# Two norms between phases, and the last one: weights of the first panel, the batches of a sum and the places of the reads

## The chip, the cores and the metric

The kernel runs on one core of one Trainium2 chip. The metric is device time in microseconds (us) of one execution, as the median of several runs. The engines are named as the profile names them: PE (matrix product), PEld (its weight loads), DVE (vector), ACT (activation), POOL, and SP, which here issues the loads and stores. The profile's times count from the start of its span.

## The reference

One inference step of a two-layer decoder for 512 prompt tokens and 8 sample tokens (NT = 520 columns), model width 1024. Layer 0 is a state-space (S5) layer, layer 1 an attention (FoX) layer; both also attend to 256 memory tokens, and both end in a causal convolutional feed-forward network (up projection to 2 x 2816, gated, down projection). Every part stands between two root-mean-square norms:

```
def rmsnorm(x, g):
    xf = x.astype(F32)
    y = xf * lax.rsqrt(jnp.mean(xf * xf, axis=-1, keepdims=True) + EPS)
    return y.astype(x.dtype) * g
```

The residual stream is `x = x + rmsnorm(part(rmsnorm(x, g_pre)), g_post)`. All is float32.

## The kernel before

Activations lie transposed: 1024 features are KD = 8 tiles of 128 partitions, and the 520 tokens are the columns, in two halves (`HALF`: 0 to 264 and 264 to 520). A float32 product is made of three faster ones: weights and activations are split into a rounded high part and a low rest (`w_hi`, `w_lo`, `x_hi`, `x_lo`), and PE adds hi x hi, hi x lo and lo x hi. A phase (win, wout, up, down, kv) is a row of panels of 128 output features. For each panel SP loads `raw[slot]`, ACT makes `w_hi[slot]` (L2200), DVE (L1237) or POOL (L975) makes `w_lo[slot]`, and PE runs the product into two PSUM banks `big[2*slot]` and `big[2*slot+1]`; slot is the panel's number modulo 2. ACT may write `w_hi` of panel q only when panel q-2, the last user of that slot, is done.

Between the phases stand three places of one form: wout of layer 0 into up of layer 0 (from about 305 us of the span), down of layer 0 into win of layer 1 (from about 710 us), and wout of layer 1 into up of layer 1 (from about 1078 us). At each the last part's output is normed, added to x, and x is split and normed again for the next phase. The order of each engine's instructions there is written out by hand:

- PE, `last_pair`: the two last panels (6 and 7), first half of the columns before the second. Beside them PE forms the mean squares of the first half (`post_stats`, L2777: 24 small products) and spreads the reciprocal roots over all partitions (`spread_row`, L2790: 8 products).
- DVE, `post_norm`: the loop over i = 0 to 17 takes steps of half and tile. Step i scales y (L1788), adds it to x for step i-1 (L1799) and makes `x_lo` for step i-2 (L1299). In between it copies the second halves of panels 6 and 7 out of PSUM (L1826), makes `w_lo` of the next phase's panels 0, 1 and 2 (L1237), and takes reciprocals of the roots (L1257). At i = 8 it waits for PE's spread of the second half's factors.
- ACT, `run_to_norm` and `post`: step i makes `x_hi` (L2260) and the square of x (L2551); in between the squares of the last panels (L2518), `w_hi` of the next panels, the roots (L2242), and copies of the finished factor rows (L2248, `copy_row`).
- PE, `first_pair`: the next phase's panels 0 and 1, in 16 blocks each of three products (L2836), one block of panel 0 as soon as its `x_lo` is there, panel 1 LAG = 4 blocks behind. `add(n, k)` (L2888) adds a tile's squares to the mean squares of the new norm, 4 small products of two passes each, one `add` per step. `spin` (L2844) are idle products that write a bank nobody reads, 4, 4, 2 and 2 of them before steps 0 to 3.

The third panel of the next phase goes into slot 0, so it waits for DVE to read panel 0 out of PSUM, and that reading needs the new norm's factor row `rstd`. In up that is L1882 and L1883, in win1 L2000 and L2002.

After down of layer 1 there is no next phase: DVE makes the last x, PE turns it back (ten tiles of up to 4 transposes, L2919, in order `TURNED_OUT`) through four `misc` banks that are used in turn, ACT copies each (L2677) and SP stores it. The bank of the last factors, `("ms", "d1", 1)`, is the one that the fourth tile wants; DVE gives it back at the end of its loop.

Of the kernel before, what the change touches and what calls it, by code (L numbers as in the profile page):

```python
# [20 lines left out]
F32 = mybir.dt.float32  # L21
# [7 lines left out]
P = 128  # L29
# [133 lines left out]
ROW = 72  # L163
# [45 lines left out]
SPLITS_KV = 6 * KD + 3 * KS  # L209
LAST_READ = 2  # L210
ACT_CHUNKS = 4
KV_HI = 4
RECIP_1, ROOT_1, HI_NEXT, ROOT_PRE, RECIP_PRE, ROWS_PRE = 6, 4, 2, 11, 13, 14
LO_FIRST, LO_NEXT, LAST_READ_END = 1, 5, 5
LAG, SPUN = 4, (4, 4, 2, 2)
K_FIRST = (2, 3)
K_BEFORE_LO = (3, 4, 6, 8, 10, 12, 14, 16, 18, 20, 22, 24)
K_BEHIND = K_BEFORE_LO[2:] + (26, 28)
# [99 lines left out]
def program(nc, I, O):  # L318
# [4 lines left out]
    with ctx:  # L323
# [152 lines left out]
        sg = a("sg", [P, NT])  # L476
        crows = yc
        a = Arena(free, top)
        ytok = [a(f"ytok{c}", [P, D]) for c in range(5)]
# [127 lines left out]
        def stat_row(job):  # L607

            return bank(job)[:, ROW:ROW + HALF[job[2]][1] - HALF[job[2]][0]]

# [600 lines left out]
        def _(dve):  # L1211
# [30 lines left out]
            def reciprocal_half(name, n):  # L1242
# [5 lines left out]
                tell(V.reciprocal(rstd[:, c0:c1], sd[:, c0:c1]), s_("rstd_ready"), nstd[0])  # L1248

            ncol = [0]  # L1250

# [516 lines left out]
            def post_norm(ph, add, name, l, stat_name, nxt, nl):  # L1768
# [3 lines left out]
                read_half(ph, 7, 0, add)  # L1772
                sync()
                last_read = LAST_READ if nxt is not None else LAST_READ_END
                reciprocal_cols(0)
# [4 lines left out]
                for i in range(2 * KD + 2):  # L1780
                    if i == (RECIP_1 if nxt is not None else KD):
                        reciprocal_cols(1)
                    if i == KD:
                        row_spread(first + 1)
                    if i < 2 * KD:
                        n, k = steps[i]
                        c = slice(*HALF[n])
                        tell(V.scalar_tensor_tensor(y[:, k, c], y[:, k, c], gain(name, k, l),  # L1788
                                                    stat_row(("ms", stats, n)), ALU.mult, ALU.mult),
                             s_("y_scaled"), done + i + 1)  # L1790
                    if i == 0:
                        read_half(ph, 6, 1, add)
                    if 1 <= i <= 2 * KD:
                        n, k = steps[i - 1]
                        c = slice(*HALF[n])
                        dve.wait_ge(s_("y_scaled"), done + i)
                        if k == KD - 1:
                            dve.sem_inc(place(("ms", stats, n))[2], 1)
                        tell(V.tensor_tensor(x[:, k, c], x[:, k, c], y[:, k, c], ALU.add), s_("x_updated"), done + i)  # L1799
                    if nxt is not None and i >= 2:  # L1800
                        n, k = steps[i - 2]
                        c = slice(*HALF[n])
                        split_lo(k, x[:, k, c], gain(nxt, k, nl), c)
                    if nxt is not None and i == LO_FIRST:
                        lo(PH[ph][2] + 8)
                    elif nxt is not None and i == LO_NEXT:
                        lo(PH[ph][2] + 9)
                    if i == last_read:
                        read_half(ph, 7, 1, add)
                        sync()  # L1810
                    if nxt is not None and i == RECIP_PRE:
                        reciprocal_cols(0)
                if nxt is not None:
                    reciprocal_cols(1)
                    lo(PH[ph][2] + 10)
                    rows_read(stat_name[1])

# [36 lines left out]
            def ffn(l):  # L1854
                for f in range(2):
# [3 lines left out]
                    if f == 0:  # L1859
                        for s in range(2):  # L1860
                            do(V.memset(uc[s][:, 0:2], 0.0))
                        sync()
                        step0 = own.n
                    done = 22 * l + 11 * f
                    with dve.Fori(0, KH) as it:
# [115 lines left out]
            def k_scores(upto):  # L1981
# [7 lines left out]
                done[0] = upto  # L1989

            for m in range(8):
                q = PH["win1"][2] + m
# [191 lines left out]
        def _(act):  # L2184
# [5 lines left out]
            def hi(kb, half_c, it=None):  # L2190
# [7 lines left out]
                if it is not None or q >= 2:  # L2198
                    act.wait_ge(panel_done, q - 1)
                A.activation(w_hi[slot][:, 0:kb, :], raw[slot][:, 0:kb, :], ACT.Copy).then_inc(hi_made, 1)  # L2200

            def run(name, work=None, ahead=True, started=True, rounded=2, last=True):
# [317 lines left out]
            def run_to_norm(ph, name, started=True):  # L2520
# [15 lines left out]
                act.wait_ge(s_("sq_used"), n0 + 8)  # L2536
                square_half(ph, 6, 0)
                square_half(ph, 7, 0)
                root_cols(name, 0)
                if (ph, name) != ("down11", "d1"):  # L2540
                    hi(PH[nxt][0], base + n)
                square_half(ph, 6, 1)

            def post(ph, stats, name, nxt, nl):

                kb, n, base, after = PH[ph]
                for i, (half, k) in by_half():
                    c = slice(*HALF[half])
                    act.wait_ge(s_("x_updated"), 2 * KD * ny[0] + i + 1)
                    split_hi(k, x[:, k, c], gain(nxt, k, nl), c)  # L2550
                    A.activation(y[:, k, c], x[:, k, c], ACT.Square).then_inc(s_("xsq_made"), 1)  # L2551
                    if i == LAST_READ:
                        square_half(ph, 7, 1)
# [6 lines left out]
                    if i == ROWS_PRE:  # L2560
                        copy_row(name, 0, ncol[0])
                root_cols(name, 1)
                hi(KD, base + n + 2)
                copy_row(name, 1, ncol[0])
# [107 lines left out]
            square_half("down11", 7, 1)  # L2672
            root_cols("d1", 1)
            for c, a_ in TURNED_OUT:
                n = P if c < 4 else NB
# [7 lines left out]
        def _(pe):  # L2683
# [98 lines left out]
            def spread_row(name, n):  # L2782

                i, o = nrow[0], bank(("ms", name, n))
                nrow[0] += 1
# [3 lines left out]
                for r, _, at in bands:  # L2789
                    ins = pe.matmul(o[:, ROW + at:ROW + at + w], ident[:, r.start:r.start + 1].to_broadcast([P, P]),  # L2790
                                    recip, start=True, stop=True)
# [32 lines left out]
            def first_pair(base, name, before):  # L2824
# [7 lines left out]
                def block(p_, s):  # L2832
                    slot, (b_, k) = (base + p_) % 2, divmod(s, KD)
                    c0, c1 = HALF[b_]
                    for n_, (w, r) in enumerate(((w_hi, x_hi), (w_hi, x_lo), (w_lo, x_hi))):
                        ins = pe.matmul(big[2 * slot + b_][:, 0:c1 - c0], w[slot][:, k, :], r[:, k, c0:c1],  # L2836
                                        start=(k == 0 and n_ == 0), stop=(k == KD - 1 and n_ == 2))
# [9 lines left out]
                for s in range(2 * KD):  # L2847
# [6 lines left out]
                    if s >= LAG:  # L2854
                        block(1, s - LAG)
                    x_split(s)
                    if s == 2 * KD - 1:
                        add(*divmod(s - 1, KD))
                        add(*divmod(s, KD))
                    block(0, s)  # L2860
                    if s == LAST_READ:
                        post_stats(before, 1)
                        add(0, 0)
                    if LAST_READ <= s < 2 * KD - 1:
                        add(*divmod(s - 1, KD))
                    if s == LAG:
# [672 lines left out]
```

## Time and profile before

| | |
|---|---|
| median of 3 runs | 1514.69 us (1514.21 to 1515.41) |
| the profiled execution | 1512.6 us |
| its span | 1510.6 us |
| PE busy | 1417.3 us (94%) |
| DVE busy | 958.8 us (63%) |
| ACT busy | 577.0 us (38%) |
| POOL busy | 626.4 us (41%) |

The span is what the profile covers; the execution's own time is 2.0 us more. Busy shares are means over all stages. A row of the timeline gives start, duration, engine, line, operation, tiles, and in brackets how long the engine stood idle before and what ended that. Durations of successive instructions on one engine overlap by a little, so a row's distance to the next start is what it costs the engine.

### The profile page before, as it was taken

How to read it: one execution, taken by the hardware profiler on the slowest of the kernel's cores; microseconds unless marked ns; L12 is line 12 of the kernel's file. 1: busy time of each engine (PE TensorE's matmuls, PEld its weight loads, DVE VectorE, ACT ScalarE, POOL GpSimd, SP SyncE). 2: the span in 40 equal slices, each digit the busy share in tenths (PEclk: the TensorE clock that was granted, in tenths of full speed). 3: DMA queues.
4: the chain of work that ended last, by engine and by line, in shares of the span. 5: the costliest groups of instructions: out<-in, count | busy, mean ns of one | idle time of the engine just before them, and what ended most of it. 6: DMA issues, size and time to landing. Idle time of an engine off the chain costs nothing.

```text
span 1510.6 us, 33769 instructions
## 1 busy us (share of the span) xinstructions
PE 1417.3 (94%) x12713; PEld 1313.0 (87%) x12713; DVE 958.8 (63%) x1661; ACT 577.0 (38%) x1025; POOL 626.4 (41%) x417
## 2 busy tenths in 40 slices
PE   6986868999999999999999989999999999999997
PEld 6985658989999999999889966557989999999997
DVE  5769966576773177764757788653677761476745
ACT  4544454354342134322434135432453421243323
POOL 1586322304443344442269878302214444334430
PEclk9997889999999999999999999999999999999999
DMA  5354464213333223332236669994212332232321
GB/s 173 113 121 80 69 161 126 84 46 98 91 105 99 75 83 97 96 91 76 81 107 190 203 190 310 314 332 150 84 57 83 97 101 80 84 97 83 105 83 63
DMA packets 289087, 180.55 MB, mean 120 GB/s; under 512 B 54248, under 2 KB 274572, under 8 KB 288924
## 3 DMA queue, kind: packets, MB, share of 16 engines
q1 hardware_dynamic: 288412, 179.07, 40.9%
q8 instruction: 66, 1.08, 0.3%
q10 hardware_dynamic: 576, 0.13, 0.1%
q14 instruction: 33, 0.27, 0.1%
HBM read 167.10 MB, written 10.63 MB: 118 GB/s over the span
## 4 chain that ended last, share of the span: by engine, by line
PE 76%; DVE 13%; issue 3%; ACT 3%; DMA 2%; SPq 1%; POOL 1%; DVEq 0%; ACTq 0%; POOLq 0%
PE big L2723 58%; PE big L2805 3%; PE misc L2919 2%; PE big L2836 2%; DVE tmp L1309 2%; PE misc L3418 1%; DVE cp L1309 1%; SPq L623 1%; DVE w_lo L1237 1%; PE misc L2790 1%; ACT w_hi L2200 1%; PE big L3117 1%; DVE sc L1986 1%; PE misc L3151 1%; DVE ast L1535 1%
## 5 line engine op out<-in xcount | busy, mean ns | idle before, releaser
L975 POOL TENSOR_TENSOR w_lo<-raw,w_hi 128x1024 fp32r<-128x1024 f32 (+2 forms) x150 | 386.3, 2576 | 705.0 <-ACT w_hi L2200 473.3
L2200 ACT ACTIVATE w_hi<-raw 128x1024 fp32r<-128x1024 f32 (+2 forms) x179 | 198.5, 1109 | 581.0 <-PE big L2723 536.9
L2723 PE MATMUL big<-x_hi,w_hi 128*128 128x264 f32 x1984 | 406.0, 286 | 8.6 <-DVE qs L2002 1.7
L2723 PE MATMUL big<-x_hi,w_lo 128*128 128x264 f32 x1984 | 400.2, 283 | 0.0
L2723 PE MATMUL big<-x_lo,w_hi 128*128 128x264 f32 x1984 | 398.2, 282 | 0.0
L2723 PEld LDWEIGHTS big<-x_hi,w_hi 128*128 128x128 f32 x1984 | 305.2, 188 | 13.6 <-issue 4.1
L2723 PEld LDWEIGHTS big<-x_lo,w_hi 128*128 128x128 f32 x1984 | 305.0, 188 | 0.0
L2723 PEld LDWEIGHTS big<-x_hi,w_lo 128*128 128x128 f32 x1984 | 304.7, 188 | 0.0
L1887 DVE SCALAR_TENSOR_TENSOR yc<-uc,convw,yc 128x512 f32<-128x512 f32 x88 | 136.8, 1554 | 113.2 <-ACT yc L2580 113.2
L2723 PE MATMUL big<-h_hi,w_hi 128*128 128x264 f32 x616 | 125.1, 284 | 6.3 <-DVE h_lo L1902 6.3
L2723 PE MATMUL big<-h_hi,w_lo 128*128 128x264 f32 x616 | 124.0, 282 | 0.0
L2723 PE MATMUL big<-h_lo,w_hi 128*128 128x264 f32 x616 | 123.9, 282 | 0.0
L2723 PEld LDWEIGHTS big<-h_hi,w_hi 128*128 128x128 f32 x616 | 94.1, 188 | 7.3 <-DVE h_lo L1902 7.1
L2723 PEld LDWEIGHTS big<-h_lo,w_hi 128*128 128x128 f32 x616 | 94.4, 188 | 0.0
L2723 PEld LDWEIGHTS big<-h_hi,w_lo 128*128 128x128 f32 x616 | 94.4, 188 | 0.0
L1119 POOL TENSOR_TENSOR areas<-areas,qb 128x768 f32<-128x768 f32 x41 | 74.9, 1840 | 11.0 <-DMA areas<-in_cache_k 10.4
L1915 DVE COPY y<-big 128x264 f32 (+1 forms) x32 | 12.2, 423 | 102.6 <-PE big L2723 102.6
L1892 DVE SCALAR_TENSOR_TENSOR yc<-uc,convw,yc 128x512 f32<-128x512 f32 x88 | 66.1, 751 | 12.7 <-DVE yc L1890 0.2
L2580 ACT ACTIVATE yc<-uc,convw 128x520 f32<-128x520 f32 x88 | 72.3, 821 | 1.1
L1230 DVE TENSOR_TENSOR sumsq<-sumsq,sq 128x520 f32<-128x520 f32 x20 | 49.4, 2468 | 11.7 <-ACT sq L2532 9.9
L2260 ACT ACTIVATE x_hi<-x,gains 128x264 fp32r<-128x264 f32 (+2 forms) x64 | 35.4, 561 | 29.9 <-DVE x L1799 22.0
L1237 DVE TENSOR_TENSOR w_lo<-raw,w_hi 128x1024 fp32r<-128x1024 f32 (+1 forms) x29 | 36.5, 1260 | 15.4 <-ACT w_hi L2200 13.7
(439 smaller groups left out, 2301.2 us busy)
## 6 DMA issues: line engine op xcount, KB each, us to landing
raw<-in_w_up SPq DMA_DIRECT2D x88, 512.0 KB, 3.9
raw<-in_w_down SPq DMA_DIRECT2D x32, 704.0 KB, 4.7
areas<-in_cache_k SPq DMA_DIRECT2D x41, 384.0 KB, 4.2
areas<-in_cache_v SPq DMA_DIRECT2D x41, 384.0 KB, 4.4
raw<-in_w_in SPq DMA_DIRECT2D x16, 512.0 KB, 4.4
raw<-in_w_out SPq DMA_DIRECT2D x16, 512.0 KB, 4.3
raw<-in_w_kv SPq DMA_DIRECT2D x12, 512.0 KB, 4.3
spare<-in_cache_k SPq DMA_DIRECT2D x12, 384.0 KB, 4.4
```

Source lines behind the costliest of these rows:

```text
L975: pool.tensor_tensor(w_lo[slot][:, 0:kb, :], raw[slot][:, 0:kb, :], w_hi[slot][:, 0:kb, :].bitcast(F32), ALU.subtract).then_inc(lo_made, 1)
L1119: own.tell(pool.tensor_tensor(p, p, qb[b % 2][:].rearrange("p (a d) -> p a d", a=2), ALU.mult), s_("k_product"), n + 1)
L1230: ins = V.tensor_tensor(sumsq[:], sumsq[:], sq[:, m % 2, :], ALU.add)
L1237: V.tensor_tensor(w_lo[slot][:, 0:kb, :], raw[slot][:, 0:kb, :], w_hi[slot][:, 0:kb, :].bitcast(F32), ALU.subtract).then_inc(lo_made, 1)
L1309: do(V.tensor_tensor(o, a_, b_, op))
L1887: st(V.scalar_tensor_tensor(yy[:, 0:T], uu[:, 1:1 + T], w_[1], yy[:, 0:T], ALU.mult, ALU.add))
L1892: st(V.scalar_tensor_tensor(yy[:, 0:T], uu[:, 0:T], w_[0], yy[:, 0:T], ALU.mult, ALU.add))
L2200: A.activation(w_hi[slot][:, 0:kb, :], raw[slot][:, 0:kb, :], ACT.Copy).then_inc(hi_made, 1)
L2260: ins = A.activation(o, src, ACT.Copy, scale=1.0 if g is None else g)
L2580: A.activation(yy[:], uu[:, 2:2 + NT], ACT.Identity, bias=convw[:, 1 - l, bass.ds(it + (f * KH + half * KF + 132), 1)], scale=convw[:, 1 - ...
L2723: ins = pe.matmul(big[2 * slot + b_][:, 0:c1 - c0], w[slot][:, k, :], r[:, c0:c1], start=(k == 0 and n_ == 0), stop=(k == kb - 1 and n_ == 2))
L2805: return pe.matmul(big[2 * slot + b_][:, 0:c1 - c0], w[slot][:, k, :], r[:, c0:c1], start=(k == 0 and n_ == 0), stop=(k == kb - 1 and n_ = ...
```

## The change

Seven edits, all at the three places between phases and at the last norm:

1. Panel 0 of the next phase gets weight buffers of its own, `first_hi` and `first_lo`. ACT fills the one between the squares of panels 6 and 7 (`hi_first`), DVE the other before the first reciprocal (`lo_first`). The block code reads them for panel 0.
2. `w_hi` of the third panel is made at step 8 of ACT's loop (`hi_third`) instead of behind the last root.
3. The second halves of panels 6 and 7 are read at i = 2 and i = 4 (they were at i = 0 and 2), `w_lo` of panel 1 at i = 6 (5), its `w_hi` at step 4 (2), the root and reciprocal of the second half at 5 and 7 (4 and 6), and its statistics at step 3 (2).
4. Panel 1 runs 5 blocks behind panel 0 (4), so the two `spread_row` tied to LAG come one step later. The spins are 0, 0, 0, 2 and 2 instead of 4, 4, 2 and 2.
5. The squares are added in four batches, behind blocks 3, 8 and 12 and ahead of block 15 (3, 5, 4 and 4 tiles), instead of one or two a step.
6. DVE waits for the copied factor rows (`rows_read`) behind two small memsets of the feed-forward phase instead of ahead of them.
7. At the last norm the second half's factors are spread into `big[2 * slot]` of down's panel 6, and ACT gives the misc bank back right behind the root.

```diff
-LAST_READ = 2
+LAST_READ = 4
-RECIP_1, ROOT_1, HI_NEXT, ROOT_PRE, RECIP_PRE, ROWS_PRE = 6, 4, 2, 11, 13, 14
-LO_FIRST, LO_NEXT, LAST_READ_END = 1, 5, 5
-LAG, SPUN = 4, (4, 4, 2, 2)
+RECIP_1, ROOT_1, HI_NEXT, ROOT_PRE, RECIP_PRE, ROWS_PRE, HI_THIRD = 7, 5, 4, 11, 13, 14, 8
+LO_NEXT, LAST_READ_END = 6, 5
+LAG, SPUN = 5, (0, 0, 0, 2, 2)
+READ_SIXTH = 2
+STATS_1, SUMMED = 3, {3: (0, 1, 2), 8: (3, 4, 5, 6, 7), 12: (8, 9, 10, 11), 15: (12, 13, 14, 15)}
...
         def stat_row(job):
-            return bank(job)[:, ROW:ROW + HALF[job[2]][1] - HALF[job[2]][0]]
+            o = big[2 * (PH["down11"][2] % 2)] if job == ("ms", "d1", 1) else bank(job)
+            return o[:, ROW:ROW + HALF[job[2]][1] - HALF[job[2]][0]]
...
+            def lo_first(q):
+                dve.wait_ge(hi_made, q + 1)
+                V.tensor_tensor(first_lo[:], raw[q % 2][:, 0:KD, :], first_hi[:].bitcast(F32),
+                                ALU.subtract).then_inc(lo_made, 1)
...
                 read_half(ph, 7, 0, add)
                 sync()
+                if nxt is not None:
+                    lo_first(PH[ph][2] + 8)
...
-                        if k == KD - 1:
+                        if k == KD - 1 and (nxt is not None or n == 0):
                             dve.sem_inc(place(("ms", stats, n))[2], 1)
...
                     lo(PH[ph][2] + 10)
-                    rows_read(stat_name[1])
...
+            def hi_first(q):
+                act.wait_ge(raw_loaded[q % 2], (q // 2 + 1) * 16)
+                A.activation(first_hi[:], raw[q % 2][:, 0:KD, :], ACT.Copy).then_inc(hi_made, 1)
+
+            def hi_third(q):
+                slot = q % 2
+                act.wait_ge(raw_loaded[slot], (q // 2 + 1) * 16)
+                act.wait_ge(panel_done, q - 3)
+                A.activation(w_hi[slot][:, 0:KD, :], raw[slot][:, 0:KD, :], ACT.Copy).then_inc(hi_made, 1)
...
                 square_half(ph, 6, 0)
+                if (ph, name) != ("down11", "d1"):
+                    hi_first(base + n)
                 square_half(ph, 7, 0)
                 root_cols(name, 0)
-                if (ph, name) != ("down11", "d1"):
-                    hi(PH[nxt][0], base + n)
-                square_half(ph, 6, 1)
+                if (ph, name) == ("down11", "d1"):
+                    square_half(ph, 6, 1)
...
+                    if i == HI_THIRD:
+                        hi_third(base + n + 2)
                 root_cols(name, 1)
-                hi(KD, base + n + 2)
                 copy_row(name, 1, ncol[0])
...
             root_cols("d1", 1)
+            sync()
+            act.sem_inc(place(("ms", "d1", 1))[2], 1)
...
-                    for n_, (w, r) in enumerate(((w_hi, x_hi), (w_hi, x_lo), (w_lo, x_hi))):
-                        ins = pe.matmul(big[2 * slot + b_][:, 0:c1 - c0], w[slot][:, k, :], r[:, k, c0:c1],
+                    wh, wl = (w_hi[slot], w_lo[slot]) if p_ else (first_hi, first_lo)
+                    for n_, (w, r) in enumerate(((wh, x_hi), (wh, x_lo), (wl, x_hi))):
+                        ins = pe.matmul(big[2 * slot + b_][:, 0:c1 - c0], w[:, k, :], r[:, k, c0:c1],
...
+                    if s == 2 * KD - 1:
+                        for a_ in SUMMED[s]:
+                            add(*divmod(a_, KD))
                     x_split(s)
-                    if s == 2 * KD - 1:
-                        add(*divmod(s - 1, KD))
-                        add(*divmod(s, KD))
                     block(0, s)
-                    if s == LAST_READ:
+                    if s == STATS_1:
                         post_stats(before, 1)
-                        add(0, 0)
-                    if LAST_READ <= s < 2 * KD - 1:
-                        add(*divmod(s - 1, KD))
+                    if s in SUMMED and s < 2 * KD - 1:
+                        for a_ in SUMMED[s]:
+                            add(*divmod(a_, KD))
```

## Rows read from the trace of the kernel before

**Rows 1.** Windows: stretch, us; busy time of each engine (count); granted clock; DMA.
```profile
320.00:330.00 10.00, 9.98 (x118) 8.12 (x118) 9.13 (x25) 6.40 (x18) 0.00 (x0) 1.00 0.21 54
```

**Rows 2.** Timeline of DVE, first place: start, us, engine, line, operation [idle before].
```profile
306.76 0.57 DVE L1257 RECIPROCAL sd<-sd 128x66 f32<-128x66 f32 x1 [1.69 <-ACT sd L2242]
308.53 0.49 DVE L1788 SCALAR_TENSOR_TENSOR y<-y,gains,misc 128x264 f32<-128x264 f32 x1 [1.20 <-PE misc L2790]
309.52 0.42 DVE L1826 COPY y<-big 128x256 f32<-128x256 f32 x1 [0.51 <-PE big L2805]
...
316.82 0.49 DVE L1299 SCALAR_TENSOR_TENSOR x_lo<-x,gains,x_hi 128x264 fp32r<-128x264 f32 x1 [0.27 <-ACT x_hi L2260]
...
321.97 0.48 DVE L1788 SCALAR_TENSOR_TENSOR y<-y,gains,misc 128x256 f32<-128x256 f32 x1 [0.86 <-PE misc L2790]
322.37 0.42 DVE L1799 TENSOR_TENSOR x<-x,y 128x264 f32<-128x264 f32 x1
...
329.85 0.47 DVE L1299 SCALAR_TENSOR_TENSOR x_lo<-x,gains,x_hi 128x256 fp32r<-128x256 f32 x1
...
337.11 1.23 DVE L1237 TENSOR_TENSOR w_lo<-raw,w_hi 128x1024 fp32r<-128x1024 f32 x1 [0.77 <-ACT w_hi L2200]
...
338.61 0.43 DVE L1882 TENSOR_TENSOR uc<-big,rstd 128x264 f32<-128x264 f32 x1 [0.26 <-PE big L2836]
```

**Rows 3.** Timeline of PE, first place.
```profile
327.36 0.32 PE L2888 MATMUL misc<-y,meanw 128*32 128x64 f32 x8
...
328.52 0.32 PE L2888 MATMUL misc<-y,meanw 128*32 128x64 f32 x8
...
334.94 0.43 PE L2888 MATMUL misc<-y,meanw 128*32 128x64 f32 x16
335.30 0.39 PE L2836 MATMUL big<-x_hi,w_hi 128*128 128x256 f32 x1
...
336.39 1.10 PE L2790 MATMUL misc<-sd,ident 128*128 128x64 f32 x8
...
339.43 0.51 PE L2723 MATMUL big<-x_hi,w_hi 128*128 128x264 f32 x2 [0.82 <-DVE uc L1883]
```

**Rows 4.** Timeline of ACT, first place.
```profile
305.11 0.42 ACT L2518 ACTIVATE sq<-y 128x264 f32<-128x264 f32 x1 [1.34 <-DVE y L1826]
...
315.33 1.04 ACT L2200 ACTIVATE w_hi<-raw 128x1024 fp32r<-128x1024 f32 x1
...
335.43 0.32 ACT L2242 ACTIVATE sd<-misc,eps 128x64 f32<-128x64 f32 x1 [2.01 <-PE misc L2888]
...
337.53 0.39 ACT L2248 ACTIVATE rstd<-misc 128x256 f32<-128x256 f32 x1 [0.46 <-PE misc L2790]
```

**Rows 5.** Timeline of DVE and PE, second place (into win1).
```profile
715.28 0.42 DVE L1826 TENSOR_TENSOR y<-y,big 128x256 f32<-128x256 f32 x1 [0.88 <-PE big L2805]
...
719.20 0.42 DVE L1826 TENSOR_TENSOR y<-y,big 128x256 f32<-128x256 f32 x1 [0.39 <-PE big L2805]
...
746.58 0.47 PE L2723 MATMUL big<-x_hi,w_hi 128*128 128x264 f32 x2 [1.74 <-DVE qs L2002]
```

**Rows 6.** Timeline of SP, and DMA issues: size, us from issue to landing.
```profile
704.20 0.43 SPq L639 DMA_DIRECT2D raw<-in_w_in  x1
...
raw<-in_w_in SPq DMA_DIRECT2D x1, 512.0 KB, 4.6
```

**Rows 7.** Timeline of the end: PE's transposes, and DVE's last additions.
```profile
1496.11 1.74 PE L2919 MATMUL misc<-ident,x 128*128 128x128 f32 x12
1502.09 5.63 PE L2919 MATMUL misc<-ident,x 128*128 128x128 f32 x28 [4.24 <-DVEq L1798]
...
1501.81 0.75 DVE L1799 TENSOR_TENSOR x<-x,y 128x256 f32<-128x256 f32 x2
```

**Rows 8.** Windows, columns as in rows 1: attention stage, and the end.
```profile
885.00:900.00 15.00, 12.03 (x109) 8.65 (x110) 11.57 (x15) 7.77 (x23) 11.92 (x7) 0.89 0.78 213
...
1502.00:1505.00 3.00, 2.91 (x14) 2.77 (x15) 0.56 (x2) 1.27 (x3) 0.00 (x0) 0.50 0.09 36
```

More of the change, by code:

```diff
@@ L477, in program @@
         crows = yc
+        first_hi = a("first_hi", [P, KD, P], F32R)
+        first_lo = a("first_lo", [P, KD, P], F32R)
         a = Arena(free, top)
@@ L1790, in post_norm @@
                              s_("y_scaled"), done + i + 1)
-                    if i == 0:
-                        read_half(ph, 6, 1, add)
                     if 1 <= i <= 2 * KD:
@@ L1803, in post_norm @@
                         split_lo(k, x[:, k, c], gain(nxt, k, nl), c)
-                    if nxt is not None and i == LO_FIRST:
-                        lo(PH[ph][2] + 8)
-                    elif nxt is not None and i == LO_NEXT:
+                    if i == READ_SIXTH:
+                        read_half(ph, 6, 1, add)
+                    if nxt is not None and i == LO_NEXT:
                         lo(PH[ph][2] + 9)
@@ L1863, in ffn @@
                         step0 = own.n
+                        rows_read(f"f{l}")
                     done = 22 * l + 11 * f
@@ L1989, in k_scores @@
                 done[0] = upto
+            rows_read("x1")
             for m in range(8):
@@ L2551, in post @@
                     A.activation(y[:, k, c], x[:, k, c], ACT.Square).then_inc(s_("xsq_made"), 1)
+                    if i == READ_SIXTH:
+                        square_half(ph, 6, 1)
                     if i == LAST_READ:
@@ L2782, in spread_row @@
             def spread_row(name, n):
-                i, o = nrow[0], bank(("ms", name, n))
+                i, o = nrow[0], stat_row(("ms", name, n))
                 nrow[0] += 1
@@ L2789, in spread_row @@
                 for r, _, at in bands:
-                    ins = pe.matmul(o[:, ROW + at:ROW + at + w], ident[:, r.start:r.start + 1].to_broadcast([P, P]),
+                    ins = pe.matmul(o[:, at:at + w], ident[:, r.start:r.start + 1].to_broadcast([P, P]),
                                     recip, start=True, stop=True)
```

## Prediction

> **What bounds the kernel now.** I read the page first: PE is busy 94% of the span, so an edit pays only where PE itself is kept from the next full panel. Then the timelines of PE, DVE and ACT at the three places between phases, and last the end of the trace. In the middle of a place PE and DVE are both nearly full, 9.98 and 9.13 of 10 us [rows 1]. PE takes 1.16 us a step (327.36 to 328.52) [rows 3], and DVE's three instructions of a step, at about 0.4 us each (321.97 to 322.37) [rows 2], take about as long. So taking PE work away lets PE wait for DVE sooner; it doesn't shorten the place by itself. What counts is the chain from DVE's first scaling (y0, 308.53) over its ninth (y8, 321.97), which waits for PE's spread, to the last root on ACT (335.43) and from there to the next full panel (339.43) [rows 2 to 4]. The second place has the same form. At the end PE stands idle for 4.24 us until DVE gives a bank back, and then still has 28 transposes to do [rows 7]: there the bound is a bank, not work.
>
> **Up to y0: nothing.** `hi_first` is one ACT copy of about 1.05 us (315.33) [rows 4] set ahead of a square before which ACT idles 1.34 us. `lo_first` is a DVE subtraction, 1.23 us, set ahead of a reciprocal before which DVE idles 1.69 us [rows 2]. Both are hidden if the weights are there. At the first and third place the load of panel 0 is issued some 8 us ahead. At the second it is issued at 704.20, takes 0.43 us to issue and 4.6 to land [rows 6]: there by about 709.2, rounded by 710.3, just when the square of panel 7 is due. I count 0; a later landing would delay everything one for one. Below nothing it can't go, since the chain up to y0 is PE's last pair, whose order stays.
>
> **y0 to y8, now 13.44 us [rows 2].** I go by differences in DVE's queue. Leaves: `w_lo` of panel 0, 1.17 (337.11 to the next start); the wait of 0.51 for panel 6, because the read moves two steps back; the old waits of 0.27 (for `x_hi` behind ACT's `w_hi`) and 0.86 (for the spread). Comes: first, `w_lo` of panel 1 waits for its `w_hi`. From the addition of x(4) ACT needs 0.45 for that to end, `x_hi` 0.41, square 0.31, the square of panel 7 0.31 and `w_hi` 1.08, together 2.56, while DVE has five instructions, 2.0: a wait of 0.56. Second, and this speaks against the change: the spread of the second half now stands behind block 5 instead of block 4, while y8 stays where it is. Behind `x_lo`(5) come its end (0.54), a block (0.36), the switch between kinds of products (0.09) and the spread (1.10 and 0.04 to DVE), 2.13, of which DVE fills 0.40: a wait of 1.73 where it was 0.86. Sum: -1.17 -0.51 -0.27 -0.86 +0.56 +1.73 = -0.52 us. At the second place the waits that leave are 0.88 and 0.39 [rows 5] instead of 0.51, and the read of panel 7 at i = 4 still comes about 0.2 early: -1.08, taken as -1.0. The bounds: if ACT's `w_hi` doesn't make DVE wait, 0.56 more gain; if PE lags and the spread comes a block pair later (0.72), that much less.
>
> **y8 to the last root, now 13.46 us [rows 2, 4].** PE has 14 batches of additions and would have 4. A batch costs its entry and exit, about 0.33 (a step of 1.16 less six products at 0.12 and less 0.11 for the addition itself; two additions start 0.36 before the next block, rows 3, against 0.25 for one). Ten fewer batches, 3.3 us of PE work, let PE fall back onto DVE's pace. The last bound is then a chain through both: y8 to `x_lo`(12) 7.88 as now (321.97 to 329.85), its end, block 12, a batch of four (0.58), two more blocks and the entries 2.49, the spread of the first half 1.14, ACT's row copy 0.29 ahead of `x_hi`(15) 0.41, the square 0.44, the last batch with the way to ACT 0.68. Sum 13.33: 0.13 us less. The spread behind block 13 instead of 12 and the batch behind 12 eat the rest. `hi_third` (1.05 on ACT at step 8) delays `x_hi`(9) by as much as its slack there, about 1 us; I count 0, at worst 0.3. If the batches of 4 and 5 weren't in that chain, 0.6 more would come out.
>
> **Last root to the next full panel, now 4.00 us.** The factor row is copied at 337.53 and done by 337.92, yet DVE reads panel 0 only at 338.61, because `w_lo` of the third panel starts at 337.11, after its `w_hi`, and holds DVE until 338.3 [rows 2, 4]. With `w_hi` made at step 8 that `w_lo` starts right behind the last reciprocal and is over before the row. DVE can then start at 337.96, 0.65 earlier. PE has four blocks behind the spread instead of three: 336.39 plus 0.91, 0.11 and 4 x 0.36 is 338.85 against 339.43. So 0.55 us, and PE's wait of 0.82 goes; late next is PE's own work. In win1 the reading starts 0.3 earlier (the old `w_lo` ended 0.3 behind the row), and PE still waits for its five instructions (1.74) [rows 5]: 0.3.
>
> `rows_read` behind the memsets and the loads of the third panel (issued sooner, needed later) are worth 0 to 0.1: the row's copy or the load ends long after or long before.
>
> **A place is thus** 0.52 + 0.13 + 0.55 = 1.2 us, the second 1.0 + 0.13 + 0.3 = 1.4. Three places: 3.8. Behind each, PE runs full panels without a gap for over 100 us, and DVE, ACT and POOL there follow the first reading, so the lead is kept.
>
> **The end.** The fourth tile no longer waits for the bank; tiles 4 to 7 wait for x up to the fourth tile of the second half at most, which DVE has by about 1499.3, and are turned while DVE goes on. What is left behind the last addition (1501.81 plus 0.75 is 1502.56) is 3 tiles, 12 transposes, instead of 28. 16 fewer at 5.63/28 = 0.20 us is 3.2, and they start 0.5 later than 1502.09: 2.7 us. These 28 ran with the granted clock at its lower level of the two (0.50, rows 8: 1.2 GHz); the 12 before ran at 1.74/12 = 0.145. If PE keeps the full clock, the last tiles pass 0.6 to 0.8 faster: up to 3.5. The stores follow ACT's copies as now. At least: if each last tile is bound by its store, 2.3. The new bank for the factors costs nothing: panel 6's first half was read 20 us before.
>
> **Sum.** 3.8 + 2.7 = 6.5 us. The profiled execution, 1512.6 us, would take 1506.1; it lies 2.1 under the median of the runs, so the median goes from 1514.69 to 1508.2.
>
> **A rule that speaks against it.** The spins fall from 12 to 4 products, and no spin stands in front of the first three steps; PE would have blocks of 0.36 us every 1.16 us there. In the attention stage, where PE is busy 12.03 of 15 us with pauses, the granted clock averages 0.89, so part of it ran at 1.2 GHz [rows 8]. The Trainium skill ("TensorE: Matmul & The Clock Gate", Part 1) says that the throttled state is the default and activity releases it. By that rule the thinned stretch may fall to the lower level; before the change it stayed at 1.00 [rows 1]. That is the second rival below.
>
> **The rivals.**
> - *The places give nothing.* The later spreads (each up to a block pair, 0.72 to 0.9 us) and the squeezed ACT queue take back what DVE is spared; only the end gains. For it: of the 1.2 us at a place, half is the difference of waits that I only worked out. Against it: the 0.55 behind the last root hangs on nothing else. Time: 1514.69 - 2.7 = 1512.0.
> - *The clock falls once in each place.* Transposes at 1.2 GHz cost 0.20 against 0.145, and a block with more columns would cost up to twice. In the chain lie a block and a spread at y8 (1.5 us of PE), or four blocks at the tail: 0.5 to 1.5 us a place, taken as 1.0. Time: 1508.2 + 3.0 = 1511.2.
> - *PE was the whole bound behind y8.* Then ten batches less give 3.3 us a place instead of 0.13, less what DVE's pace allows (about 1.7 us, PE's lag at the last `x_lo`): 1.5 more a place. For it: the row of 9.98 of 10. Against: DVE's step is as long. Time: 1503.7.
> - *Slower: the clock falls and stays low.* In a place PE has 32 blocks, four spreads and the additions, some 18 us of work at full clock in the 26 us between its last pair and the next panel. At the lower clock throughout these are over 30 us, so 4 or more us lost at each place, from the point where the low level lasts beyond some 10 us (the slack of 8 is used up). 3 x 4 - 2.7 = 9 us slower: 1524. Against it: the blocks from y8 on come every 0.6 us, denser than the stage that averaged 0.89.
>
> **How the numbers follow.** Forecast 0.55, places give nothing 0.17, clock falls once 0.13, PE the whole bound 0.08, slower 0.05, and 0.02 for a late landing at the second place with little else changed. The kernel's runs spread over 1.2 us, so 0.2% (3.0 us) is about what can be told from no change. Faster by over 0.2%: the forecast, PE the whole bound, and most of the clock case (3.5 us), 0.73. Within 0.2%: the empty places and the rest, 0.20. Slower 0.07, with the possibility of a stall I don't see. The forecast's own bounds: 0.6 more or 0.7 less a place, 0.8 more or 0.4 less at the end: 1505.6 to 1510.7. To leave out no more than two in ten I stretch the upper end to the empty places, and reach 1505.6 to 1512.4.
>
> **What would show it.** Right: y0 at the same 308.5; y8 about 0.5 earlier with a wait of about 1.7 before it; the last root about 0.65 earlier; no wait for DVE's L1883 before the third panel; 1.2 us less at the first place; and PE's last run of transposes 12 long, from about 1498.8 (1502.6 less the lead of 3.8), with the span ending near 1504.1. Wrong: `hi_first` pushing the square of panel 7 back, a granted clock under 1.00 between 312 and 322, x_lo steps longer than 1.16, or a PE that still waits at the end for a bank.

## The result, and the profile after

The changed kernel takes 1506.65 us (median of 7 runs, 1497.84 to 1508.84) against 1514.69 (7 runs, 1511.0 to 1516.74): ratio 0.9939, 95% interval 0.992 to 0.9958. That is 9.2 us by the ratio, 8.0 by the medians; forecast were 6.5, and 1505.6 to 1512.4 as the range. The median lies inside that range; by the ratio the time is 1505.45, just under it. A second comparison (e13 below), 10 runs against 15, gave 1507.01 against 1512.39, ratio 0.9955 (0.9938 to 0.9971), 6.8 us. The 31 runs of the kernel before in a third comparison lay between 1505.61 and 1519.53: single executions differ by more than the change is worth.

The profiled execution of after took 1497.84 us, its span 1495.9, the fastest of all 17 runs of this kernel. Its 14.7 us less of span must be taken apart before anything is read from them. I cut both spans at the same instructions: the start of each last pair of panels on PE, and the first product of the first full panel behind each place (all in us, worked out from the timelines).

| stretch | before | after | difference |
|---|---|---|---|
| start to first place | 298.6 | 296.7 | -1.9 |
| first place | 40.8 | 39.3 | -1.50 |
| up and down, layer 0 | 362.0 | 361.8 | -0.2 |
| second place | 45.1 | 43.4 | -1.75 |
| layer 1 up to wout's last pair | 325.3 | 320.8 | -4.5 |
| third place | 40.8 | 39.3 | -1.46 |
| up and down, layer 1 | 362.0 | 362.0 | 0.0 |
| last pair to the end | 35.9 | 32.6 | -3.3 |

8.0 us stand where the change is. The other 6.7 stand where not a line was changed, and nothing there is fixed: they are below.

The first place, DVE (start, duration, line, operation, idle before it):

```profile
303.19 1.22 DVE L1258 TENSOR_TENSOR first_lo<-raw,first_hi 128x1024 fp32r<-128x1024 f32 x1
304.77 0.57 DVE L1268 RECIPROCAL sd<-sd 128x66 f32<-128x66 f32 x1 [0.36 <-ACT sd L2266]
306.54 0.89 DVE L1801 SCALAR_TENSOR_TENSOR y<-y,gains,misc 128x264 f32<-128x264 f32 x2 [1.20 <-PE misc L2820]
...
314.89 1.23 DVE L1242 TENSOR_TENSOR w_lo<-raw,w_hi 128x1024 fp32r<-128x1024 f32 x1 [0.60 <-ACT w_hi L2212]
...
319.19 0.48 DVE L1801 SCALAR_TENSOR_TENSOR y<-y,gains,misc 128x256 f32<-128x256 f32 x1 [1.56 <-PE misc L2820]
...
331.47 0.48 DVE L1310 SCALAR_TENSOR_TENSOR x_lo<-x,gains,x_hi 128x256 fp32r<-128x256 f32 x1 [2.00 <-ACT x_hi L2284]
...
333.20 1.16 DVE L1242 TENSOR_TENSOR w_lo<-raw,w_hi 128x1024 fp32r<-128x1024 f32 x1
...
335.19 0.43 DVE L1893 TENSOR_TENSOR uc<-big,rstd 128x264 f32<-128x264 f32 x1 [0.81 <-ACT rstd L2272]
```

`lo_first` sits in what was 1.69 us of idle time and leaves 0.36. From y0 (306.54) to y8 (319.19) it is 12.65 us instead of 13.44 [rows 2], though y8 waits 1.56 instead of 0.86. Before the third panel DVE no longer comes late through its own `w_lo` but waits 0.81 for the row.

ACT and PE at the same place:

```profile
301.76 1.05 ACT L2217 ACTIVATE first_hi<-raw 128x1024 fp32r<-128x1024 f32 x1
303.19 0.42 ACT L2542 ACTIVATE sq<-y 128x264 f32<-128x264 f32 x1 [0.38 <-DVE y L1836]
...
321.90 1.04 ACT L2224 ACTIVATE w_hi<-raw 128x1024 fp32r<-128x1024 f32 x1
...
332.38 0.31 ACT L2266 ACTIVATE sd<-misc,eps 128x64 f32<-128x64 f32 x1 [0.64 <-PE misc L2919]
334.48 0.38 ACT L2272 ACTIVATE rstd<-misc 128x256 f32<-128x256 f32 x1 [1.78 <-PE misc L2820]
```
```profile
318.16 1.00 PE L2820 MATMUL misc<-sd,ident 128*128 128x64 f32 x8
...
320.48 0.39 PE L2867 MATMUL big<-x_hi,first_hi 128*128 128x264 f32 x1 [0.91 <-DVE x_lo L1310]
...
323.29 0.78 PE L2919 MATMUL misc<-y,meanw 128*32 128x66 f32 x40
...
336.01 0.50 PE L2753 MATMUL big<-x_hi,w_hi 128*128 128x264 f32 x2
```

The last root stands 13.19 us behind y8 instead of 13.46, the next full panel 3.63 behind the root instead of 4.00 [rows 3, 4]. PE now waits for `x_lo`, 0.91 here: it has fallen back onto DVE. The batch of five tiles takes 0.71 us to the next block.

The second place, ACT and PE: the load of panel 0 is now what `first_hi` waits for, and it comes in time with 0.40 us to spare [rows 6].

```profile
705.16 1.06 ACT L2217 ACTIVATE first_hi<-raw 128x1024 fp32r<-128x1024 f32 x1 [1.40 <-DMA raw<-in_w_in]
706.62 0.43 ACT L2542 ACTIVATE sq<-y 128x264 f32<-128x264 f32 x1 [0.40 <-DVE y L1836]
```
```profile
741.20 0.48 PE L2753 MATMUL big<-x_hi,w_hi 128*128 128x264 f32 x2 [1.15 <-DVE qs L2014]
```

The end, PE; before, 12 transposes and then 28 behind a wait of 4.24 us [rows 7]:

```profile
1484.56 2.17 PE L2950 MATMUL misc<-ident,x 128*128 128x128 f32 x16
1488.55 1.53 PE L2950 MATMUL misc<-ident,x 128*128 128x128 f32 x12 [1.81 <-DVE x L1810]
1491.06 1.53 PE L2950 MATMUL misc<-ident,x 128*128 128x128 f32 x12 [0.98 <-DVE x L1810]
```

16, 12 and 12: the fourth tile goes at once, the next three beside DVE, and the last three 1.53 us at 0.13 us a transpose, against 0.20 before.

In what is left, the clock differs. Windows of the kernel before (first fence) and after (second): the start up to 300 us, and the attention stage; columns as in rows 1, the granted clock third from the end.

```profile
0.00:300.00 300.00, 246.68 (x2521) 223.00 (x2522) 216.91 (x322) 136.38 (x268) 129.78 (x201) 0.91 0.46 117
860.00:1030.00 170.00, 156.50 (x1455) 102.04 (x1457) 120.96 (x217) 68.17 (x187) 82.20 (x49) 0.96 0.85 277
```
```profile
0.00:300.00 300.00, 246.56 (x2537) 222.49 (x2538) 219.64 (x323) 138.19 (x270) 138.09 (x201) 0.93 0.46 117
860.00:1030.00 170.00, 156.92 (x1517) 102.00 (x1516) 117.93 (x221) 69.08 (x188) 82.18 (x49) 0.99 0.85 279
```

In both windows this execution of after had more of the full clock, and the stretches that they lie in, the start and layer 1, are shorter. Over its 7 runs the mean granted clock and the time go together: 0.984 with 1497.84, 0.980 with 1502.84, and 0.972 to 0.975 with the five from 1505.87 to 1508.84.

### The profile page after: what moved, and what is told of

It reads as the page before. It is cut to its first block, busy times and chain, and to the rows that moved or that the text cites. A ratio compares the mean times of both kernels' runs of the same rounds, so it can differ in the third digit from the quotient of the medians.

```text
span 1495.9 us, 33667 instructions
## 1 busy us (share of the span) xinstructions
PE 1396.9 (93%) x12665; PEld 1297.7 (87%) x12665; DVE 958.9 (64%) x1661; ACT 576.1 (39%) x1025; POOL 633.2 (42%) x417
## 4 chain that ended last, share of the span: by engine, by line
PE 68%; DVE 14%; POOL 6%; issue 4%; ACT 3%; SPq 2%; DMA 2%; DVEq 0%; ACTq 0%; POOLq 0%
PE big L2753 53%; PE big L2835 3%; PE misc L2950 2%; SPq L628 2%; POOL s5s L984 1%; DVE y L1801 1%; DVE tmp L1320 1%; POOL e_tmp L984 1%; DVE x L1810 1%; PE misc L3449 1%; DVE sc L1997 1%; DVE x_lo L1310 1%; POOL e_r L984 1%; PE misc L2820 1%; POOL w_lo L980 1%
## 5 line engine op out<-in xcount | busy, mean ns | idle before, releaser
L2212 ACT ACTIVATE w_hi<-raw 128x1024 fp32r<-128x1024 f32 (+2 forms) x173 | 192.1, 1111 | 569.2 <-PE big L2753 536.5
L2284 ACT ACTIVATE x_hi<-x,gains 128x264 fp32r<-128x264 f32 (+2 forms) x64 | 35.3, 561 | 36.9 <-DVE x L1810 28.9
L1893 DVE TENSOR_TENSOR uc<-big,rstd 128x264 f32<-128x264 f32 x88 | 37.5, 426 | 12.3 <-PE big L2753 10.6
```

The lines of the kernel that those rows point to most:

```text
L1893: st(V.tensor_tensor(uu[:, 2:266], big[2 * slot][:, 0:264], rstd[:, 0:264], ALU.mult))
L2284: ins = A.activation(o, src, ACT.Copy, scale=1.0 if g is None else g)
```

## The experiments

All lengths are us. "Place" is from the start of the last pair to the first full panel, "y0 to y8", "y8 to root" and "root to panel" are its parts on DVE, ACT and PE; third places agree with first ones within 0.03 unless noted. Twelve of the fourteen profiles with their stretches (e9 and e12 are told in the text). Place 1 of e13 and of e10 and place 2 of e3 hold a stretch at the lower clock that lengthened them:

| kernel | y0 to y8 | y8 to root | root to panel | place 1 | place 2 | layer 1 to wout | end |
|---|---|---|---|---|---|---|---|
| before | 13.44 | 13.46 | 4.00 | 40.82 | 45.13 | 325.3 | 35.9 |
| e1, end alone | 13.44 | 13.44 | 3.99 | 40.78 | 45.12 | 324.5 | 32.6 |
| e4, batches alone | 13.00 | 13.13 | 3.98 | 40.03 | 44.36 | 324.4 | 36.9 |
| after | 12.65 | 13.19 | 3.63 | 39.32 | 43.38 | 320.8 | 32.6 |
| after once more (e13) | 12.67 | 13.67 | 3.63 | 39.81 | 43.38 | 323.9 | 32.4 |
| e2, without the end | 12.66 | 13.20 | 3.62 | 39.32 | 43.36 | 326.2 | 36.8 |
| e3, without batches | 13.11 | 13.51 | 3.62 | 40.08 | 46.42 | 323.8 | 32.9 |
| e5, third panel late | 12.67 | 13.14 | 3.99 | 39.64 | 43.53 | 323.7 | 32.4 |
| e10, no spins | 12.66 | 13.61 | 3.63 | 39.75 | 43.37 | 323.7 | 32.4 |
| e6, spread ahead | 11.24 | 13.20 | 3.63 | 37.92 | 41.97 | 323.0 | 33.3 |
| e7, weights early | 11.98 | 13.19 | 3.63 | 38.64 | 42.69 | 324.5 | 32.8 |
| e11, e6 and e7 | 10.73 | 13.20 | 3.63 | 37.40 | 41.37 | 325.7 | 32.5 |

**e1: the end alone.** The kernel before with the seventh edit (`stat_row`, the `sem_inc` on ACT, none on DVE for the last half).

> The kernel before with the seventh edit alone: the last factors go into a bank of the panels, and the misc bank is given back behind the root. My theory: the whole of what the end gained belongs to this edit, 3.3 us (from the start of the last pair of panels to the end of the span 35.6 before, 32.3 after), and the three places keep their lengths (52.8 us from last pair to fourth full panel at the first). Time about 1511.4. Rival A, that the end also gained from the reads moved by the third edit: about 2.5 here. Rival B, that the attention stage between the second and third place became shorter through an edit at the places: here it stays at the 370.4 us of before (from the start of down's last pair to wout's last pair) or differs only by whole stretches of low clock.

Measured: 1510.53 us (10 runs), ratio 0.9973 (0.9958 to 0.9989). The end takes 32.6 instead of 35.9, the places what they took. The whole 3.3 is this edit. The moved reads give next to nothing at the end: y0 to y8 there is 9.13 here against 8.99 in after, where a wait of 0.74 for panel 7 has taken the place of one of 0.88 for panel 6.

**e2: without the end.** After, with those lines taken back.

> The changed kernel without the seventh edit: only the three places are changed. My theory: the places give 1.5, 1.7 and 1.5 us, 4.7 together, and the end takes the 35.6 us of before: about 1510.0. What is over or under that comes from stretches at the lower clock in the state-space and attention stages, which differ from execution to execution. Rival: the places also shorten the attention stage by some 2 to 5 us, in every execution: 1505 to 1508.

Measured: 1509.08 us (10 runs), ratio 0.9975 (0.996 to 0.9991), that is 3.8 us; the interval holds the expected 4.7. The places are those of after to 0.02, the layer between them took 326.2, more than before. The rival falls: the places don't shorten the attention stage. The end took 36.8, 0.9 more than in the kernel before, and 36.9 in e4: in both the low clock at the end began 5 us earlier.

**e3: without batches.**

```diff
-STATS_1, SUMMED = 3, {3: (0, 1, 2), 8: (3, 4, 5, 6, 7), 12: (8, 9, 10, 11), 15: (12, 13, 14, 15)}
+STATS_1, SUMMED = 3, {3: (0, 1, 2), **{s: (s - 1,) for s in range(4, 15)}, 15: (14, 15)}
```

> The changed kernel with the squares added one tile a step again (three behind block 3, then one each, two at the end). My theory, that the place runs at DVE's pace and the ten saved batches (3.3 us of PE) mostly turn into PE waiting: 0.3 us longer a place than the changed kernel, so the last root 0.3 later after the ninth scaling. Rival, that PE's additions were the bound: 1.5 us or more longer a place, 5 together.

Measured: 1510.4 us (10 runs), ratio 0.9985 (0.9966 to 1.0004). A place is 0.76 longer than after's: between my 0.3 and the rival's 1.5. 0.45 of it stands between y0 and y8, where this expectation had none: one `add` stands ahead of the spread that y8 waits for, and the wait is 2.01 instead of 1.56. The second place is 2.3 longer still, all of it between y8 and the last root (15.79 against 13.51 at the first place), because the clock fell there:

```profile
724.70:728.10 3.40, 2.34 (x22) 1.89 (x22) 1.39 (x5) 0.83 (x2) 0.00 (x0) 0.98 0.52 154
728.10:731.50 3.40, 2.73 (x17) 2.30 (x17) 3.40 (x10) 2.86 (x6) 0.00 (x0) 0.50 0.03 5
731.50:734.80 3.30, 3.30 (x27) 2.51 (x26) 3.13 (x9) 2.55 (x8) 0.00 (x0) 0.50 0.00 0
```

**e4: batches alone.** The kernel before with after's four batches in `first_pair`.

> The kernel before with the squares added in the four batches and nothing else. My theory: 0.6 us less a place (the last root earlier, the wait for the third panel's low weights as before), 1512.9 in all. Rival, PE as the bound: 1.5 to 3 us a place, 1506 to 1510. Second rival: the batch behind block 12 delays the spread behind it and nothing is left: 1514.7.

Measured: 1511.07 us (10 runs), ratio 0.9994 (0.9977 to 1.001), which tells nothing of 2.3 us; the stretches do. A place is 0.79 shorter (0.77 at the second and third), again in both parts, 0.44 and 0.33. The expected 0.6 had all of it behind y8. DVE's wait before y8 shows the first:

```profile
321.83 0.48 DVE L1789 SCALAR_TENSOR_TENSOR y<-y,gains,misc 128x256 f32<-128x256 f32 x1 [0.42 <-PE misc L2791]
```

0.42 instead of 0.86 [rows 2], since the spread follows its block directly: it starts 0.12 us behind the start of the block's last product, where it was 0.47 with an addition between. The spread itself took 1.00 instead of the 1.10 of the kernel before:

```profile
320.83 1.10 PE L2790 MATMUL misc<-sd,ident 128*128 128x64 f32 x8
```
```profile
320.79 1.00 PE L2791 MATMUL misc<-sd,ident 128*128 128x64 f32 x8
```

PE as the whole bound (1.5 to 3 us a place) is out from both sides.

**e5: the third panel's weights late.**

```diff
-                    if i == HI_THIRD:
-                        hi_third(base + n + 2)
                 root_cols(name, 1)
+                hi(KD, base + n + 2)
```

> The changed kernel with the third panel's high weights made behind the last root again, as before the change. My theory: the way from the last root to the next full panel at the first and third place goes from 3.6 back to 4.0 us, nothing else moves: 39.7 a place instead of 39.3. Rival: ACT's copy of 1.05 us at step 8 costs as much in the loop as it saves behind it; then the place stays at 39.3, with a shorter way from the ninth scaling to the last root (under 13.0 instead of 13.2).

Measured: one run, 1506.33 us, beside a single 1513.65 of the kernel before, as in e6, e7 and e10. Root to panel is 3.99 again, y8 to root 0.05 shorter: the copy at step 8 costs 0.05 and gives 0.36, 0.32 in all, and 0.15 at the second place.

**e6: the spread ahead of the block.** DVE's largest wait in after's first stretch is the one that the prediction held against the change.

```diff
+                    if s == LAG:
+                        spread_row(before, 1)
                     x_split(s)
                     block(0, s)
...
-                    if s == LAG:
-                        spread_row(before, 1)
-                    elif s == KD + LAG:
+                    if s == KD + LAG:
                         spread_row(name, 0)
```

> The changed kernel with the spread of the old norm's second half ahead of block 5 of panel 0 instead of behind it. DVE waits 1.56 us for it before the ninth scaling; ahead of the block PE waits for nothing but the reciprocal. My theory: that wait falls to about 0.3, first to ninth scaling 12.65 becomes 11.4, and since DVE's pace is what counts behind it, the place falls from 39.3 to about 37.8 (and 43.4 to 41.8). Rival: PE's work behind the ninth scaling is the bound now and takes it back: first to ninth 11.4, but ninth to last root 14.0 or more, the place at 39.

Measured: one run, 1499.6 us. y0 to y8 11.24, the two other parts untouched, 1.40 less a place. My theory holds, the rival doesn't: what is won before y8 comes out behind it whole.

**e7: the second panel's weights early.** `if i == HI_NEXT - 1` instead of `HI_NEXT` for `hi` in ACT's `post`.

> The changed kernel with the second panel's high weights made at step 3 of ACT's loop instead of step 4. My theory: DVE's wait of 0.60 us for them before the low weights goes; first to ninth scaling 12.65 becomes 12.05, the place 38.7. Rival: the wait moves to the high part of x four behind the weights, or to panel 7 not being done: 39.3.

Measured: one run, 1501.74 us. 0.67 less before y8, 0.68 a place, as expected.

**e10: no spins.** `SPUN = (0, 0, 0, 0, 0)`.

> The changed kernel without the four idle products left at the places. My theory: 39.3 a place as with them, granted clock 1.00 or a single stretch of 3.4 us at the lower level that PE's own waits swallow (the kernel without the end's edit had one at 728 us and was no longer at that place). Rival, that the spins hold the clock: a lower clock at two or three of the three places and 0.5 to 3 us more at each.

Measured: one run, 1503.93 us. The clock fell at all three places. Windows around the first fall of this kernel:

```profile
318.50:321.90 3.40, 2.22 (x16) 2.04 (x17) 1.84 (x6) 0.83 (x2) 0.00 (x0) 0.97 0.51 140
321.90:328.70 6.80, 6.18 (x62) 5.47 (x62) 6.80 (x19) 5.47 (x13) 0.00 (x0) 0.51 0.09 15
```

It cost 0.43 at the first place, 0.52 at the third (39.83) and nothing at the second, where the low stretch was half as long (3.4 us) and came later in the place. So the rival is right on the clock in this execution, and its price is at the low end of what was expected: DVE stays fully busy (6.80 of 6.80), and PE has slack to swallow most of it. But four spins don't hold the clock either. e2, with after's places, had a fall at the second place at no cost; the second profile of after (e13) had falls at the first and the second and paid 0.48 at the first. Counted over all profiles, one execution each: with the twelve spins of before (before, e1, e4) the clock fell at none of nine places, with four spins at four of thirty, without spins at three of three.

**e13, e11, e9: after once more, two edits, three edits.** Run side by side. e11 is e6 and e7 together. e9 has besides:

```diff
                         for a_ in SUMMED[s]:
                             add(*divmod(a_, KD))
+                        spread_row(name, 0)
...
-                    if s == KD + LAG:
-                        spread_row(name, 0)
...
-                    if i == ROWS_PRE:
+                    if i == ROWS_PRE + 1:
```

> The changed kernel itself once more, beside the next ones on one chip. My theory: its fixed parts are 8.0 us shorter than before (places 1.5, 1.75, 1.5, end 3.3), and the rest of the difference seen so far is clock luck in the state-space and attention stages: ratio 0.9947, within 0.993 to 0.996. Rival, that the attention stage is shorter in every execution: ratio 0.993 or less and the stage near 320.8 us again in the profile instead of 323 to 326.

> The changed kernel with the spread of the old norm's second half ahead of block 5 (1.4 us less a place alone) and the second panel's high weights at step 3 (0.67 less alone). My theory: both shorten the same stretch, first to ninth scaling, so the spread then waits for the reciprocal: together 1.7 to 2.0 a place, places of 37.5, 41.5 and 37.5, and 5 to 6 us under the changed kernel in all, about 1500.5. Rival: PE, now with hardly a wait, is the bound and gives 1.4 only: 1502.

> As the kernel with the two edits, and the spread of the new norm's first half moved behind the last batch of squares, its copy on ACT behind the last square. DVE waits 2.0 us for the last high part of x behind that copy. Theory A: the last root comes 1.0 earlier but PE then has the spread between it and the full panels: ninth scaling to root 12.2, root to next panel 4.5, nothing or 0.1 us won or lost a place. Theory B: PE had 0.9 us of waits there to fill: 0.5 us a place less, 37.0.

Measured: after 1507.01 us (10 runs), ratio 0.9955 (0.9938 to 0.9971); the layer between the places took 323.9, so 320.8 was luck, not the change. e11 1499.98 us (6 runs), ratio 0.991 (0.9886 to 0.9933): the fastest of the kernels that ran more than once, 7.0 under the changed kernel by the medians and 1.9 a place shorter, with 0.31 us left of the wait before y8:

```profile
317.84 0.48 DVE L1801 SCALAR_TENSOR_TENSOR y<-y,gains,misc 128x256 f32<-128x256 f32 x1 [0.31 <-PE misc L2820]
```

e9 took 1501.4 us (6 runs), ratio 0.9921 (0.9897 to 0.9946), and its places 37.79 are 0.4 longer than e11's. Neither theory: y8 to root became 13.60 instead of 13.20. ACT shows why:

```profile
330.79 0.40 ACT L2576 ACTIVATE y<-x 128x256 f32<-128x256 f32 x1
333.76 0.39 ACT L2272 ACTIVATE rstd<-misc 128x264 f32<-128x264 f32 x1 [2.57 <-PE misc L2820]
334.05 0.31 ACT L2266 ACTIVATE sd<-misc,eps 128x64 f32<-128x64 f32 x1
```

The row's copy waits 2.57 us for the moved spread, and the root, whose sum PE finished before that spread, is queued behind the copy on ACT. I had moved the spread off PE's way to the root and left it on ACT's.

**e12: the copy alone moved.** e11 with only the last line of e9.

> As the kernel with the two edits, and only ACT's copy of the new norm's first factor row behind the last square instead of ahead of the last x_hi; PE's order stays. Theory A, that PE sets the last batch of squares: DVE's wait of 2.0 us before the last x_lo goes, but the root comes at most 0.2 earlier. Theory B, that this wait was in the chain: 0.7 to 1.5 us less from the ninth scaling to the last root (13.2 now).

Measured: one run, 1498.6 us; places 37.39, 41.37 and 37.38, to 0.01 those of e11. DVE's wait before the last `x_lo` shrank from 2.0 to 0.18 us, and y8 to root stayed at 13.19: that wait was in no chain, and PE sets the last batch.

```profile
330.53 0.48 DVE L1310 SCALAR_TENSOR_TENSOR x_lo<-x,gains,x_hi 128x256 fp32r<-128x256 f32 x1 [0.18 <-ACT x_hi L2284]
```

## Why the prediction was off

The direction and most of the mechanism were right. What failed are sizes, above all the wait before y8: the fixed parts were 1.5 us short, the places at 3.8 where they gave 4.7 and the end at 2.7 where it gave 3.3. In two terms the path was wrong as well: what sets the last root, and what the next panel waits for. And the range went by the spread of three runs. The terms, one by one:

- **Up to y0**: 0 forecast, 0.07 less at the first and third place. The margins were as narrow as said: 0.38 and 0.40 us before the squares, 0.36 before the reciprocal.
- **y0 to y8**: -0.52 forecast, -0.79 measured; -1.0 and -1.25 at the second place. This is the term that was furthest off, and the failed step in it is "of which DVE fills 0.40: a wait of 1.73 where it was 0.86". The wait was 1.56. The spread behind block 5 was entered with 1.10 us, its length behind an addition; directly behind a block it took 1.00 (after at 318.16, e4). And the instruction ahead of a wait fills its whole 0.48, not the 0.40 that it costs when the next one follows. The other new wait was 0.60 for 0.56. The rest of the miss, 0.14, is the queue itself: without its waits it went from 11.80 to 10.49, 1.31 less and not 1.17, because there is one wait less at which two instructions don't overlap (0.08), and because the addition ahead of the old `w_lo` took 0.42 instead of 0.35. That the batches give 0.45 here (e3, e4) was in the sum, unnamed: the 0.86 was struck out whole, and the 1.73 has no addition ahead of the spread. I then forgot it when I wrote down what e3 and e4 should show.
- **y8 to the last root**: -0.13 forecast, -0.27 measured, of which the batches are 0.33 (e4) and `hi_third` +0.05 (e5). The chain that the forecast adds up, from the spread over ACT's row copy, `x_hi`(15) and its square to the last batch, isn't the one that sets the root: e12 took the row copy out of it and nothing moved. The three blocks of PE behind the spread take as long, 2.05 us from the spread to the last batch in e11 and in e12. The spread was again 1.00 for 1.10. Ten batches less, by the prediction's estimate 3.3 us of PE work, are 0.77 us a place in both parts. That PE's busy share was 9.98 of 10 [rows 1] and PE was still not the whole bound is the main reading that held.
- **Last root to the next panel**: -0.55 forecast, -0.37 measured. DVE's own `w_lo` is out of the way as told. But "DVE can then start at 337.96" has the first reading 0.04 behind the end of the row's copy, and it comes 0.33 behind (334.48 plus 0.38, then 335.19); it starts 0.37 earlier after the root than before, not 0.65, and the next panel gains just that. "Late next is PE's own work" is wrong for the same reason: the two readings still end last, 0.2 behind what PE's last block allows. At the second place -0.24 for -0.3.
- **Places**: 1.2, 1.4, 1.2 forecast, 1.50, 1.75, 1.46 measured: 4.7 instead of 3.8.
- **The end**: 2.7 forecast with the clock low and up to 3.5 with the clock at full; measured 3.3, and 3.3 again with the edit alone. PE's pauses became 1.81 and 0.98 us instead of 4.24, and in after the last transposes ran at 0.13 us. The low clock is not always gone with the long wait: in e6, which has the edit, the last 24 transposes took 0.19 us each and the end 33.3, 2.6 less than before; in e3 it was 3.0. So the 2.7 was a fair figure for the case that it names, and which case came was up to the execution.

```profile
1489.50 4.48 PE L2950 MATMUL misc<-ident,x 128*128 128x128 f32 x24 [1.81 <-DVE x L1810]
```

- **"The lead is kept"** held: up and down take 361.7 to 362.1 us in every kernel.
- **"The kernel's runs spread over 1.2 us"** was read from three runs; the seven of this comparison spread over 5.7, and 31 later ones over 13.9. That is why a comparison can land 1.2 us beyond the fixed 8.0 (0.9939) or 1.2 short of it (0.9955). The lower bound allowed for 9.1 us in all, and nothing in it for this spread.

The rival of the clock was no rival but a companion: it fell in some executions at one or two places, in e10 at three, and cost 0 to 0.5 us each time, once 2.3 in a kernel where PE had less slack. The Trainium skill ("TensorE: Matmul & The Clock Gate", Part 1) has activity as what releases the throttle; the trace agrees as far as it goes, with 0.51 behind a stretch in which PE was busy 2.22 of 3.40 us. "The places give nothing", "PE was the whole bound" and the slower case are out by e2 to e4.

What stays open is where the spread comes from. The layer between the second and third place took 320.8 to 326.2 us over the fourteen profiles, without any order by kernel but with one by clock: 0.99 over the layer in the shortest (after), 0.97 in the two longest (e2 with 326.2, e11 with 325.7), 0.98 in the eleven between. The whole layer in after (first fence) and in e2 (second):

```profile
741.20:1061.97 320.77, 304.09 (x2692) 244.32 (x2693) 209.22 (x361) 115.23 (x248) 191.45 (x101) 0.99 0.70 220
```
```profile
744.56:1070.77 326.21, 310.17 (x2693) 247.73 (x2694) 208.29 (x361) 115.15 (x248) 191.24 (x101) 0.97 0.69 216
```

For the same work PE was busy 6.1 us less in the shorter one, and the layer is 5.4 us shorter. That the clock is the cause is likely by this, but no run set it, and why it falls in one execution and not in another isn't shown.

## What to carry to other kernels

When an edit moves work on a busy engine, ask at each wait of the other engine what the busy one was doing in it: here 0.44 us hid in a wait that my expectations of e3 and e4 had taken for unchanged. A length read from a row holds for what stood ahead of it there: the same eight products took 1.10 us behind an addition and 1.00 behind a block, and an instruction costs 0.08 more when a wait follows. An engine at 99% busy can still have little say in the time; removing some 3.3 us from it gave 0.77, moving one operation of 1.0 us ahead of a block that it didn't need gave 1.4. And where single runs differ by more than the change, cut the profiles at the same instructions: stretches repeated to 0.03 us where the clock held, while medians of ten runs did not tell 2 us.

## What the hardware showed that I had not expected

Executions of the kernel before differed by 13.9 us (31 runs), and the mean granted clock of a run went with its time: 0.979 for the shortest (1505.61), 0.970 for the longest (1519.53). A fall of the clock in a place cost little as long as DVE set the pace: 6.8 us at 0.51 were 0.43 us of time in e10, and 2.3 in e3, where PE had an addition in every step.
